# Recurrences of tiles 2 and 3 laid over 50 and 58 tokens, with steps placed by TensorE work

### What is the reference?

```python
def decoder_layer(x, shift_prev, wkv0, conv_buf, ssm0, lp, chunked):
    mix, st = time_mix(x, shift_prev, wkv0, conv_buf, ssm0, lp, chunked)
    x1 = layer_norm(DN_ALPHA * x + mix, lp['ln1_g'], lp['ln1_b'])
    ff = peer_ffn(x1, lp['peer_wq'], lp['peer_subkeys'], lp['peer_u'], lp['peer_v'])
    x2 = layer_norm(DN_ALPHA * x1 + ff, lp['ln2_g'], lp['ln2_b'])
    return x2, st

def peer_ffn(x, wq, subkeys, u_tab, v_tab):
    ...
    s1, i1 = lax.top_k(s[:, :, 0], PEER_TOPK)
    s2, i2 = lax.top_k(s[:, :, 1], PEER_TOPK)
    cand = (s1[..., :, None] + s2[..., None, :]).reshape(T, PEER_HEADS, PEER_TOPK * PEER_TOPK)
    sc, ci = lax.top_k(cand, PEER_TOPK)
    ...
        hpre = jnp.einsum('tkd,td->tk', u_tab[e_b], x_b)
        return jnp.einsum('tk,tkd->td', g_b * jax.nn.gelu(hpre, approximate=False), v_tab[e_b])
```

### What was edited?

Three tables change, and each step of a recurrence is placed at a share of the matmul work listed ahead of it instead of at its index. Tile 0 keeps its even steps. No instruction's operands, waits or counts change; only places in the fixed order do, and so the order of instructions on each engine. The fronts and choices of tiles 2 and 3 move with `BEGINS`, 4 and 5 tokens earlier; tile 2's recurrence begins at 96.5 in place of 120 and ends at 146.5 in place of 151, tile 3's begins at 212 in place of 246 and ends at 270 in place of 277.

```diff
-BEGINS = (-160.0, 3.0, 118.0, 244.0)
+BEGINS = (-160.0, 3.0, 114.0, 239.0)
 STRETCH = (1.0, 1.0, 1.0, 1.07)
 CHOOSE_PACE = (0.55, 0.58, 0.78, 0.78, 1.2)
-RECUR_SPAN = 31.0
+RECUR_FROM = (BEGINS[0] + 2.0, 5.0, 96.5, 212.0)
+RECUR_SPAN = (31.0, 31.5, 50.0, 58.0)
...
-R_AT, G_AT = ({name: i / len(steps) for i, name in enumerate(steps)} for steps in (R_STEPS, G_STEPS))
+R_WORK = dict(pairs=1.85, x=1.4, tm=1.2, tt=1.25, turn=0.7, w=2.0, u=1.05, s=1.15, o=2.6)
+G_WORK = dict(bg=0.2, selg=1.2, e=0.5, exps=0.5, v=0.7, k=0.7, selb=1.2, ke=0.9, kk=1.2, lg=0.6, kq=1.2, intra=0.5, x=0.95, tm=0.75, tt=0.7,
+              gw=1.1, gu=1.1, go=2.1, gs=1.1)
+
+
+def spaced(steps, work):
+
+    cost = [work.get(name.rstrip("0123456789"), 0.3) for name in steps]
+    return {name: sum(cost[:i]) / sum(cost) for i, name in enumerate(steps)}
+
+
+R_EVEN, G_EVEN = ({name: i / len(steps) for i, name in enumerate(steps)} for steps in (R_STEPS, G_STEPS))
+R_AT, G_AT = spaced(R_STEPS, R_WORK), spaced(G_STEPS, G_WORK)
+
+
+def recur_at(n, name, rwkv):
+
+    even, weighed = (R_EVEN, R_AT) if rwkv else (G_EVEN, G_AT)
+    return RECUR_FROM[n] + RECUR_SPAN[n] * (weighed if n else even)[name]
...
 def recur_r_pe(m, pe, n):
...
-    at = lambda name: begins(n) + 2 + RECUR_SPAN * R_AT[name]
+    at = lambda name: recur_at(n, name, True)
...
 def states_at():
-    return begins(NT - 1) + 2 + RECUR_SPAN + 0.3
+    return RECUR_FROM[NT - 1] + RECUR_SPAN[NT - 1] + 0.3
```

More of the change, by code:

```diff
@@ L995, in recur_g_pe @@
     S_, b, i, ps, G = m["gs"], recur_buffers(m, n), recur_inputs(m, n), m["ps"], GB
-    at = lambda name: begins(n) + 2 + RECUR_SPAN * G_AT[name]
+    at = lambda name: recur_at(n, name, False)
     wait = lambda name, k: S_.wait(pe, n, name, k)
```

### What does the profiler show before the change?

One profiled execution on the slowest core, in us unless ns is written; L12 is line 12 of the kernel. 1 busy time (PEld: TensorE's weight loads), 2 busy tenths in 40 slices (PEclk: granted clock), 3 DMA queues, 4 the chain that ended last, 5 costly groups with the idle time before them and its releaser, 6 DMA issues. The chain is left out here.

```text
span 2167.9 us, 32130 instructions
## 1 busy us (share of the span) xinstructions
PE 1626.5 (75%) x12765; PEld 974.2 (45%) x12789; DVE 1336.0 (62%) x2996; ACT 398.7 (18%) x754; POOL 1019.4 (47%) x1091
## 2 busy tenths in 40 slices
PE   7998879897978785598888656888776555656555
PEld 7887866864655552065655302666553000100000
DVE  4296177784645458865545777645456875676745
ACT  1321332241222011113401201223012000100000
POOL 0000020004645555665545566645455677777774
PEclk9997999996989996599999756979998555555555
DMA  9214286656999999999999999989999999999997
GB/s 253 77 49 136 80 223 183 225 177 225 358 369 400 399 401 407 377 355 388 394 399 400 412 403 382 383 304 398 399 400 404 401 402 405 406 406 397 406 407 273
DMA packets 271257, 718.93 MB, mean 332 GB/s; under 512 B 29220, under 2 KB 77823, under 8 KB 270075
## 3 DMA queue, kind: packets, MB, share of 16 engines
q0 software_dynamic: 151904, 554.59, 66.3%
q1 hardware_dynamic: 116552, 161.44, 21.7%
q10 hardware_dynamic: 2650, 0.85, 0.2%
HBM read 695.58 MB, written 21.30 MB: 331 GB/s over the span
## 5 line engine op out<-in xcount | busy, mean ns | idle before, releaser
L2558 DVE CUSTOM_DVE_ANT_0 arena<-arena,ps 128x1024 f32<-128x1024 f32 x520 | 634.5, 1220 | 523.1 <-PE ps L2611 331.7
L2458 POOL DMA_INDIRECT arena<-peer_u_dram,arena x520 | 503.2, 968 | 500.6 <-DVE arena L2558 415.9
L2503 POOL DMA_INDIRECT arena<-peer_v_dram,arena x520 | 489.0, 940 | 163.6 <-issue 152.5
L2611 PE MATMUL ps<-arena 48*128 48x512 bf16 x1040 | 264.7, 501 | 338.3 <-DVE arena L2558 325.6
L1318 PE MATMUL ps<-arena 128*128 128x128 f32 (+1 forms) x3072 | 415.7, 291 | 85.9 <-DMA arena<-w_in_dram 35.1
L1318 PEld LDWEIGHTS ps<-arena 128*128 128x128 f32 x3072 | 380.6, 200 | 178.7 <-issue 123.0
L2624 PE MATMUL ps<-arena 128*32 128x512 f32 x2080 | 397.1, 847 | 24.0 <-DMA arena<-peer_v_dram,arena 23.8
L2611 PEld LDWEIGHTS ps<-arena 48*128 48x128 bf16 x1040 | 53.7, 98 | 648.7 <-DVE arena L2558 574.0
L2592 ACT ACTIVATE arena<-arena 128x4 f32<-128x4 f32 x130 | 26.8, 206 | 910.1 <-DVE arena L2558 909.8
L388 PE MATMUL ps<-arena 128*128 128x260 f32 (+1 forms) x704 | 131.7, 349 | 3.9 <-ACT arena L466 3.9
L388 PEld LDWEIGHTS ps<-arena 128*128 128x128 f32 x704 | 116.4, 193 | 18.1 <-ACT arena L466 4.0
(11 more groups left out here) (367 smaller groups left out, 1805.6 us busy)
## 6 DMA issues: line engine op xcount, KB each, us to landing
arena<-w_in_dram SPq DMA_DIRECT2D x40, 1024.0 KB, 13.1
arena<-peer_wq_dram SPq DMA_DIRECT2D x32, 1024.0 KB, 14.6
arena<-w_out_dram SPq DMA_DIRECT2D x16, 1024.0 KB, 15.7
arena<-w_in_dram SPq DMA_DIRECT2D x30, 512.0 KB, 4.1
arena<-peer_u_dram,arena POOLq DMA_INDIRECT x520
arena<-peer_v_dram,arena POOLq DMA_INDIRECT x520
arena<-w_branch_a_dram SPq DMA_DIRECT2D x8, 1024.0 KB, 14.8
arena<-w_branch_b_dram SPq DMA_DIRECT2D x8, 1024.0 KB, 16.7
```

The lines of the kernel that those rows point to most:

```text
L2458: pool.indirect_dma_start(m["arena"][:, at:at + D], None, m["a"]["peer_u"][0], offsets(m, k)).then_inc(m["sem"](f"e_u{k % RU // UB}"), 16)
L2503: pool.indirect_dma_start(e["V"][j % RV], None, a["peer_v"][0], offsets(m, j)).then_inc(v_in[j % RV // BATCH], 16)
L2558: dve.tensor_tensor_reduce(u, u, ps[:, 0:2, :], 1.0, 0.0, ALU.mult, ALU.add, e["hp"][:, c:c + 1]).then_inc(sem("e_h"), 1)
L2611: mm = pe.matmul(ps[:, h, :], e["pick"][r, i:i + 1].to_broadcast([3 * GROUP, P]), e["xp"][r, g % 2, :], start=True, stop=True)
```

### How fast was the old version?

| what | value |
|---|---|
| time, median of 3 runs | 2159.38 us (2156.59 to 2170.63) |
| span of the profiled execution | 2167.9 us |
| TensorE busy | 1626.5 us (75%) |
| VectorE busy | 1336.0 us (62%) |
| GpSimd busy | 1019.4 us (47%) |
| ScalarE busy | 398.7 us (18%) |
| DMA | 718.93 MB, mean 332 GB/s |
| dot products, L2558 | 520 of 1,220 ns; idle before them 523.1 us, of it 331.7 after L2611 |
| row gathers, L2458 and L2503 | 520 each, 968 and 940 ns to issue |

### What was predicted before the run?

The prediction took the DMA engines to bound the kernel from about 660 us on, at 402 to 405 GB/s. Gains of 12 + 6 + 2 less 4 made 16 us of 2159.4: 2143 us, range 2122 to 2165.

### Faster or slower?

Change in run time: +1.7%.

The changed kernel took 2204.53 us (median of 5 runs, 2190.54 to 2210.94), against 2159.38 us before. The ratio is put at 1.0174, with a 95% interval of 1.0139 to 1.0209; the quotient of the two medians, 1.0209, lies at its upper end. So it is slower by 1.4 to 2.1%. Runs more than 1.5% above the fastest of the same kernel are left out of all ratios here.

A forecast was written before the change was run, and what follows sets the result against it.

The forecast's parts named there:

- The bound: From about 660 us on, DMA engines limit the kernel at 402 to 405 GB/s; the rate falls only beside the recurrences.
- the charge of 4 us: Recurrences beginning beside a choice: extra masks on busy VectorE and the earlier wait for tile 2's inputs cost 4 us.
- The 6 us: Beside tile 2's recurrence (370 GB/s for 160 us): placing steps by work and spreading them wins back 6 of 12.7 us.
- the way to the other side: Beside the choice, full VectorE and TensorE waiting for tile 2's inputs starve gathers: near 2175 us; over 1% slower given 0.08.
- The 12 us from tile 3: Beside tile 3's recurrence (342 GB/s for 120 us): weighted steps spread over 58 tokens win back 12 of 17.9 us.
- The 2 us from weighed steps in tile 1: At tile 1's end (359 GB/s for 40 us, 4.3 us lost), weighted steps win back 2 us.

### Why was the prediction wrong?

The forecast was 2143 us, 16 less than the 2159.38 before; the median measured was 2204.53 us. The main cause: tile 2's recurrence starts too early, at token 96.5, beside the choice of experts of tile 1 and ahead of its own inputs. With the steps of all recurrences spaced evenly, putting that start back behind the choice, over 31 tokens, brought the kernel from 1.0164 (1.0114 to 1.0215) to 1.0050 (1.0016 to 1.0083) of the time before; by the medians alone the step is from 1.0144 to 1.0088. In the traces tile 2's stretch (848 to 1060 us) lost 12.2 us before the change and 30.2 us after it. Lost means the stretch's length times the share missing from 402 GB/s.

- **The bound was right.** The forecast said that DMA bounds the token loop at about 402 GB/s and only stalls cost time. The stretches at the recurrences, which run under that rate, account for 17.8 of the 20.8 us between the two traces; from 660 to 848, from 1060 to 1255 and from 1460 to 2100 us both run at 401 to 403 GB/s.
- **The step that failed is the charge of 4 us** for masks beside a choice and for the earlier wait for inputs. The stretch of 848 to 944 us alone lost 26.5 us, where it had lost 7.6: 18.9 us more. The 6 us that the forecast counted on from tile 2's old dip did not come either: from 945 to 1060 us the loss went from 4.6 to 3.7 us. Both parts of the charge were named in the forecast, as the way to the other side; their size was wrong, and the 2175 us that it gave for that way was too low as well.
- **The wait for the inputs could have been read before.** The load is issued at about token 94, and TensorE stood at the step that needs it 6 us later, but it takes 16.5 us. It took as long in the kernel before, where 79 us passed from the issue to that step (841.82 to 920.62 us). TensorE waited 10.4 us and the tokens with it. Issuing the load ahead of the stores removed that wait and gave 1.0125 (1.0081 to 1.0169); starting at 102 in place of 96.5, with the same end, gave 1.0073 (1.0048 to 1.0097).
- **VectorE beside the choice.** The forecast had the number, 36.3 us busy of 40, and priced it too low. After the load had come, from 866 to 880 us, VectorE was busy 13.05 of 14 us, and at 912 us TensorE stood 4.29 us for one mask that queued behind choice steps. With the wait for the load gone the gathers still waited 41.0 us for the dot products from 850 to 950 us (26.3 us before the change), and the dot products of tokens 96 and 120 lay 86.8 us apart (95.9 in the change, 71.0 before it). How the loss divides between the load and VectorE is not settled: moving to 102 takes away the wait and 5.5 tokens beside the choice at once, and the interval of the run with the earlier load overlaps the change's.
- **The 12 us from tile 3 were mis-sized: about 3 us came.** The dip in the DMA rate did leave 1380 to 1460 us (337 to 405 GB/s), as forecast, but a new one came at 1255 to 1380 us (385 to 351 GB/s), where the recurrence now lies beside the choice of tile 2. Spreading moved the stall more than it thinned it.
- **The 2 us from weighed steps in tile 1 had the wrong sign.** That stretch (500 to 660 us) lost 2.7 us more. Weighed steps alone, on the kernel before, made it 2.07% slower (1.0117 to 1.0298). In the change as made the totals can't be told from those with even steps (1.0174 and 1.0164), so the two costs do not simply add. Why is not shown. In the longer spans of tiles 2 and 3 a mask gets more room, and at tile 2 the early start stalls the tokens anyway, which may hide it. In tile 1 the cost is there: its tokens 2 to 40 took 126.5 to 133.4 us in the five traces with weighed steps over 31.5 tokens and 123.2 to 126.0 in the three with even steps.
- **Still open:** even steps with tile 2 late are still 0.5% slower than before (1.0016 to 1.0083). The earlier fronts (with tile 2's recurrence at 116 in place of 120) and tile 3's spread are what is left in that kernel; neither was tried alone with even steps. Its trace points to tile 2: 848 to 1060 us lost 19.8 us there (355 and 372 GB/s in its two parts) against 12.2 before, while tile 3's stretch, 1255 to 1460 us, lost 18.1 against 18.2.

The Trainium skill, "Perfetto Trace Analysis", section "Optimization Strategy", says that a kernel whose most-contended engine changes from one regime to the next may gain from interleaving those regimes. Here two stages that share a busy engine were interleaved, and the kernel lost (1.0174): the recurrence was moved beside a choice that already held VectorE 36.3 of 40 us.

### What carries over to other kernels?

In engines with a fixed order, a step placed ahead of its inputs is a wait for everything behind it: before moving work forward, read from the trace when its last input lands (here 16.5 us after issue), not when it is asked for. Moving work to where one engine is free helps only if the engines it hands over to are free as well; price each hand-over by the queue on the other engine, not by busy time. When steps are placed by one engine's work, leave the steps of the other engines room for their own time (here 0.18 tokens in place of 0.5 went with a loss of 2%). And two such costs should be undone together before either is judged.

### What did the runs show of the hardware?

A single load of 3,328 KB took 16.5 us while the gathers ran, about 207 GB/s, half of the 402 that all queues move together. The Trainium skill, "DMA: Bandwidth & Descriptors", section "Queues, rings and completion order", says that each DMA engine takes turns between the queues that have work; half the rate beside one other busy queue agrees with that. From 838 to 862 us the queue of the load and of the stores ahead of it had 49.0% of the DMA engines' time and the gathers' queue 53.1%. Half is no fixed share: issued ahead of the stores, the same load took 13.3 us, about 256 GB/s. SyncE spent 6.11 us on issuing twelve stores of 64 KB, and the load stood behind them: it was issued at 844.96 us, the stores from 838.80 us on.
